# First two k tiles of two weight blocks ahead, gate rows in step, decay-rate steps later, 148 own columns

**Trace summary.** One profiled execution on the slowest core, in us unless ns is written; L12 is line 12 of the kernel. 1 busy time (PEld: TensorE's weight loads), 2 busy tenths in 40 slices (PEclk: granted clock), 3 DMA queues, 4 the chain that ended last, 5 costly groups with the idle time before them and its releaser, 6 DMA issues.

```text
span 741.2 us, 10441 instructions; the slowest of 8 cores (737.2 to 741.2 us)
## 1 busy us (share of the span) xinstructions
PE 717.0 (97%) x4369; PEld 639.4 (86%) x4369; DVE 422.8 (57%) x601; ACT 278.1 (38%) x338; POOL 17.6 (2%) x37
## 2 busy tenths in 40 slices
PE   6979999999999999999999999999999999999993
PEld 5867888877788898988989889898999999999992
DVE  3887998777788865828658286684742122110111
ACT  5818656555675532424324243242410121110010
POOL 0000000000010000000000000000100000000000
PEclk9998999999999999999999999999999999999997
DMA  8634443333432180450703405131488999997003
GB/s 253 204 112 121 121 108 96 92 105 93 141 67 86 58 169 29 123 103 29 169 29 116 110 29 124 44 100 44 101 261 239 331 331 328 330 320 250 1 1 33
DMA packets 29838, 100.12 MB, mean 135 GB/s; under 512 B 3864, under 2 KB 5936, under 8 KB 29792
## 3 DMA queue, kind: packets, MB, share of 16 engines
q1 hardware_dynamic: 28144, 94.81, 43.6%
q0 software_dynamic: 1648, 4.64, 3.9%
HBM read 97.73 MB, written 1.71 MB: 134 GB/s over the span
## 4 chain that ended last, share of the span: by engine, by line
PE 90%; DVE 2%; ACT 1%; issue 0%; DVEq 0%; ACTq 0%
PE ps L512 36%; PE ps L496 36%; PE ps L670 6%; PE ps L503 4%; PE ps L709 3%; PE ps L724 1%; PE ps L692 1%; PE ps L712 1%; PE ps L682 1%; PE ps L725 1%; PE ps L697 0%; DVE xc L1010 0%; PE ps L726 0%; DVE pre L1013 0%; ACT xc L770 0%
## 5 line engine op out<-in xcount | busy, mean ns | idle before, releaser
L496 PE MATMUL ps<-u,w_hi 128*128 128x512 f32 x736 | 199.6, 393 | 1.0 <-DVE w_lo L1013 0.8
L496 PEld LDWEIGHTS ps<-u,w_hi 128*128 128x128 f32 x736 | 136.6, 188 | 30.3 <-issue 1.8
L496 PE MATMUL ps<-u,w_lo 128*128 128x512 f32 x368 | 113.4, 389 | 0.0
L512 PEld LDWEIGHTS ps<-u_own,w_raw 128*128 128x128 f32 x640 | 82.7, 189 | 4.4 <-issue 3.8
L512 PE MATMUL ps<-u_own,w_raw 128*128 128x147 f32 x640 | 83.3, 288 | 0.0
L496 PEld LDWEIGHTS ps<-u,w_lo 128*128 128x128 f32 x368 | 69.1, 188 | 14.7
L1013 DVE TENSOR_TENSOR pre<-ps,rstd 128x1024 f32<-128x1024 f32 x23 | 28.1, 1223 | 63.0 <-PE ps L496 62.9
L1010 DVE SCALAR_TENSOR_TENSOR conv<-pre,small,conv 128x1024 f32<-128x1024 f32 x48 | 61.5, 1281 | 3.7 <-ACT conv L770 1.0
L770 ACT ACTIVATE conv<-pre,small 128x1024 f32<-128x1024 f32 x16 | 19.9, 1244 | 82.5 <-DVE pre L1013 82.5
L1013 DVE TENSOR_TENSOR w_lo<-w_raw,w_hi 128x1024 fp32r<-128x1024 f32 (+1 forms) x40 | 39.6, 1006 | 11.5 <-ACT w_hi L770 11.5
L770 ACT ACTIVATE pre<-conv 128x1024 f32<-128x1024 f32 x16 | 17.0, 1060 | 61.2 <-DVE xm_lo L1013 61.2
(11 more groups left out here) (214 smaller groups left out, 1179.3 us busy)
## 6 DMA issues: line engine op xcount, KB each, us to landing
w_raw<-in_w SPq DMA_DIRECT2D x101, 512.0 KB, 5.8
tail_p<-in_w SPq DMA_DIRECT2D x36, 512.0 KB, 14.7
tail_u<-in_w SPq DMA_DIRECT2D x16, 512.0 KB, 16.2
tail_s<-in_w SPq DMA_DIRECT2D x16, 512.0 KB, 13.8
x_raw<-in_x_t SPq DMA_DIRECT2D x8, 512.0 KB, 11.5
rb<-out_rows POOLq DMA_DIRECT2D x8, 221.5 KB, 6.0
c<-in_c POOLq DMA_DIRECT2D x8, 128.5 KB, 6.0
out_c<-cend POOLq DMA_DIRECT2D x8, 128.5 KB, 6.5
```

The source lines that it names most:

```text
L496: mm = nc.tensor.matmul(ps[:, bank + half, :], wp, xp[:, half * HALF:(half + 1) * HALF], start=(k == 0 and t == 0), stop=(k == len(pairs) ...
L512: mm = nc.tensor.matmul(out, w[:, k * P:(k + 1) * P], x(k), start=(first and k == 0), stop=(last and k == KB - 1))
```

**Timings so far.**

- time, median of 3: 743.17 us (743.06 to 744.08)
- profiled execution, time: 743.14 us
- its span (core 4, the slowest; cores 737.2 to 741.2): 741.2 us
- mean granted TensorE clock, core 4: 0.989
- TensorE matmul busy: 717.0 us (97%)
- VectorE / ScalarE busy: 422.8 us (57%) / 278.1 us (38%)
- chain that ended last: PE 90%, DVE 2%, ACT 1%
- PE waits, longest: 3.9 us before L503, for r_f

**Computes.**

```python
u = rmsnorm(x, norm_mix)
proj = u @ w_in                      # D_MODEL 1024 -> xr, gr, xm, zm, pi, pf, ga, gb
xr_c, conv_r_new = causal_conv(xr, conv_r, cw_r, cb_r)
h_seq, h_last = rglru(xr_c, h_r, wa, ba, wx, bx, lam)   # log_a = -8 * r * softplus(-lam)
y_a = h_seq * gelu(gr)
xm_c = silu(causal_conv(xm, conv_m, cw_m, cb_m)[0])
q, k, v = xm_c @ wq, xm_c @ wk, xm @ wv                 # per head, 8 heads
ig, lf = pi + b_if[:H_ML], log_sigmoid(pf + b_if[H_ML:])  # the gate rows
h_m, C, n, m = mlstm_chunkwise(q, k, v, ig, lf, C, n, m)
y_b = sigmoid(zm) * h_m
mix = sigmoid(ga) * (y_a @ wpa) + sigmoid(gb) * (y_b @ wpb)
x = x + mix @ w_out
h = relu(rmsnorm(x, norm_mlp) @ w_up)
x = x + (h * h) @ w_down                                # D_FF = 4096
```

**Change tried.** The first 256 columns (k tiles 0 and 1) of the chunks of xr 0 and of the gates are fetched by transfers of their own behind x tile 0, and rounded and split by themselves; the other 768 columns of both come behind x tile 2. TensorE's gate products run in the same k step as the first block's (before, they lagged by two k tiles). ScalarE copies the own columns of u between the tiles and loads the table of the square root ahead of the root. On VectorE the sum of the gate rows moves ahead of the taps of block 0, and fifteen small decay-rate steps move from before the reciprocal to behind the gate rows; TensorE waits for the sum of the gate rows, no longer for the scaled rows, before the first pair products. The own columns are 148, not 147.

```diff
--- before.py
+++ after.py
@@ -46,7 +46,7 @@
 FB = D_FF // P
 COLS = SEQ
 HALF = COLS // 2
-OWN = 147
+OWN = 148
 OWN0 = COLS - OWN
 Q_COLS = OWN + OWN % 2
 SAMPLE0 = COLS - DEC_SEQ
@@ -194,7 +194,7 @@
 ROWS_DVE, ROWS_ACT = 17, 9
 ROWS_EACH = 3
 ROWS_LAST = 1 + -(-(ROWS_DVE - 2) // ROWS_EACH)
-GATES_LAG = 2
+HEAD = 2 * P
 Y_PARTS = ((0, 3), (3, 6), (6, KB))
 C_STEPS = 16
 
@@ -314,6 +314,8 @@
 
 
     const_set, const_dve = sem("constants_set"), sem("conv_start_zeroed")
+    head_in = [sem(f"first_k_tiles_in{i}") for i in range(2)]
+    head_hi, head_lo = sem("first_k_tiles_hi"), sem("first_k_tiles_lo")
     gain_in, small_in, limits_in = sem("gain_in"), sem("small_in"), sem("limits_in")
     x_in = [sem(f"x_in{j}") for j in range(KB)]
     raw_in = [sem(f"raw_in{j}") for j in range(TAIL_SLOTS + 1)]
@@ -405,6 +407,9 @@
                     sp.wait_ge(lo_ok, split_done(name))
                 else:
                     sp.wait_ge(used, used_by(*name))
+            if i < 2:
+                sp.dma_start(raw_of(i)[:, HEAD:], w_d[i, :, HEAD:CHUNK]).then_inc(raw_ready(i)[0], 16)
+                return
             if i == TAIL0 + SLOTS:
                 sp.wait_ge(used, used_by("xm", 2 * KB - 1))
             if i == TAIL0 + SLOTS + U_SLOTS:
@@ -418,8 +423,12 @@
         sp.dma_start(small[:, S_GAIN:S_GAIN + KB], small_d[:, S_GAIN:S_GAIN + KB]).then_inc(gain_in, 16)
         for j in range(KB):
             sp.dma_start(x_raw[:, j, :], x_t[j]).then_inc(x_in[j], 16)
-            if j < 2:
-                weights(j)
+            if j == 0:
+                for i in range(2):
+                    sp.dma_start(raw_of(i)[:, 0:HEAD], w_d[i, :, 0:HEAD]).then_inc(head_in[i], 16)
+            if j == 2:
+                for i in range(2):
+                    weights(i)
         sp.dma_start(small[:, 0:S_GAIN], small_d[:, 0:S_GAIN]).then_inc(small_in, 16)
         sp.dma_start(small[:, S_GAIN + KB:], small_d[:, S_GAIN + KB:]).then_inc(small_in, 16)
         for i in range(2, CHUNKS):
@@ -560,16 +569,18 @@
             mm.then_inc(norm_mm, 1)
 
 
-        ready(("xr", 0))
         for k in range(KB):
+            if k == 0:
+                pe.wait_ge(head_lo, 1)
+            if k * P == HEAD:
+                ready(("xr", 0))
             mm = first_part(k)
             if k == KB - 1:
                 mm.then_inc(used, 1)
-            if k == GATES_LAG:
+            if k == 0:
+                pe.wait_ge(head_lo, 2)
+            if k * P == HEAD:
                 ready(("gates",))
-            if k >= GATES_LAG:
-                gates_part(k - GATES_LAG)
-        for k in range(KB - GATES_LAG, KB):
             mm = gates_part(k)
         mm.then_inc(used, 1)
 
@@ -599,7 +610,8 @@
             pe.wait_ge(taps_ok, TAIL * n + TAIL)
 
             if n == 0:
-                pe.wait_ge(gate_rows, 1)
+                pe.wait_ge(gate_lo, 1)
+                pe.wait_ge(gate_sum, 1)
                 pe.wait_ge(std_ok, 1)
             else:
                 pe.wait_ge(r_ok, n)
@@ -793,27 +805,40 @@
             act.wait_ge(x_in[j], 16)
             a(u_hi[:, j, :], x_raw[:, j, :], ACT.Copy, u_hi_ok, scale=gain(0, j))
 
+        def own_part(j):
+            a(u_own[:, j, :], x_raw[:, j, own], ACT.Copy, u_own_ok, scale=gain(0, j))
+
+        def first_hi(i, name, cols):
+            act.wait_ge(*((head_in[i], 16) if cols.start == 0 else raw_ready(i)))
+            a(hi_of(name)[:, cols], raw_of(i)[:, cols], ACT.Copy, head_hi if cols.start == 0 else hi_ok)
+
+        firsts = (("xr", 0), ("gates",))
         u_part(0)
-        w_hi_part(("xr", 0))
+        for i, name in enumerate(firsts):
+            first_hi(i, name, slice(0, HEAD))
         u_part(1)
-        w_hi_part(("gates",))
+        own_part(0)
         u_part(2)
         square(0)
+        for i, name in enumerate(firsts):
+            first_hi(i, name, slice(HEAD, CHUNK))
         for j in range(3, KB):
+            own_part(j - 2)
             u_part(j)
             square(j - 2)
         for j in range(KB - 2, KB):
+            own_part(j)
+        for j in range(KB - 2, KB):
             square(j)
-        for j in range(KB):
-            a(u_own[:, j, :], x_raw[:, j, own], ACT.Copy, u_own_ok, scale=gain(0, j))
+        w_hi_part(("xr", 1))
         act.wait_ge(small_in, 32)
-
+        act.wait_ge(c_dve, 1)
+        a(c8[:, 2, :], c8[:, 1, :], ACT.Exp, c_act, scale=-1.0)
         act.wait_ge(used, used_by("xr", 0))
         act.wait_ge(u_own_ok, KB)
         a(pre[:, TAIL:], long_a, ACT.Copy, first_out)
-        w_hi_part(("xr", 1))
-        act.wait_ge(c_dve, 1)
-        a(c8[:, 2, :], c8[:, 1, :], ACT.Exp, c_act, scale=-1.0)
+
+        nc.scalar.activation(warm[:], eps_c[:], ACT.Sqrt)
         act.wait_ge(norm_mm, 1)
         a(rstd[:], long_c, ACT.Sqrt, std_ok, scale=1.0 / D_MODEL, bias=eps_c[:, 0:1])
 
@@ -1015,11 +1040,7 @@
         def w_lo_part(name):
             dve.wait_ge(hi_ok, split_done(name))
             hi, lo, raw = hi_of(name), lo_of(name), raw_of(AT[name])
-            if name[0] == "gates":
-
-                half = lambda w: w.rearrange("p (k c) -> p k c", c=P)[:, :, P // 2:]
-                tt(half(hi), half(raw), half(hi.bitcast(F32)), ALU.subtract, lo_ok)
-            elif name[0] == "kqv":
+            if name[0] == "kqv":
                 for at, done in ((slice(4 * P, CHUNK), v_lo), (slice(0, 4 * P), lo_ok)):
                     tt(lo[:, at], raw[:, at], hi[:, at].bitcast(F32), ALU.subtract, done)
             else:
@@ -1059,13 +1080,27 @@
             dve.wait_ge(u_hi_ok, j + 1)
             stt(u_lo[:, j, :], x_raw[:, j, :], gain(0, j), u_hi[:, j, :].bitcast(F32), ALU.mult, ALU.subtract, u_lo_ok)
 
+        def first_lo(name, cols):
+            hi, lo, raw = hi_of(name), lo_of(name), raw_of(AT[name])
+            head = cols.start == 0
+            dve.wait_ge(*((head_hi, split_done(name)) if head else (hi_ok, split_done(name))))
+            if name[0] == "gates":
+
+                half = lambda w: w[:, cols].rearrange("p (k c) -> p k c", c=P)[:, :, P // 2:]
+                tt(half(hi), half(raw), half(hi.bitcast(F32)), ALU.subtract, head_lo if head else lo_ok)
+            else:
+                tt(lo[:, cols], raw[:, cols], hi[:, cols].bitcast(F32), ALU.subtract, head_lo if head else lo_ok)
+
+        firsts = (("xr", 0), ("gates",))
         dve.wait_ge(gain_in, 16)
         u_low(0)
-        w_lo_part(("xr", 0))
+        for name in firsts:
+            first_lo(name, slice(0, HEAD))
         u_low(1)
-        w_lo_part(("gates",))
         u_low(2)
         add_square(0)
+        for name in firsts:
+            first_lo(name, slice(HEAD, CHUNK))
         for j in range(3, KB):
             u_low(j)
             add_square(j - 2)
@@ -1074,10 +1109,6 @@
         for j in range(KB - 2, KB):
             add_square(j)
         w_lo_part(("xr", 1))
-        dve.wait_ge(c_act, 1)
-        for k in range(1, C_STEPS):
-            dve.wait_ge(c_dve, k)
-            rate_steps[k]().then_inc(c_dve, 1)
         dve.wait_ge(std_ok, 1)
         V.reciprocal(rstd[:], rstd[:]).then_inc(rstd_ok, 1)
 
@@ -1177,13 +1208,15 @@
                 xclo_ok)
 
         long_out(0, rg(0, 8, TAIL))
-        rg_taps(0)
-        dve.wait_ge(used, used_by("gates"))
-
         dve.wait_ge(gate_lo, 1)
         tt(r_F[:], long_b[0:32 + HEADS], r_F[:], ALU.add, gate_sum)
+        rg_taps(0)
         dve.wait_ge(gate_sum, 1)
         tt(r_f[:], r_F[:], rstd[0:32 + HEADS], ALU.mult, gate_rows)
+        dve.wait_ge(c_act, 1)
+        for k in range(1, C_STEPS):
+            dve.wait_ge(c_dve, k)
+            rate_steps[k]().then_inc(c_dve, 1)
         for n in range(KB):
 
             w_lo_part(a_name(n + 2))
```

**Predicted.** TensorE, busy 97% of the span, was taken as the bound. Gains of 1.9 (first block), 3.9 (wait) and 2.6 us (clock), gross 8.4, less 1.5 for waits and 1.2 for wider products, net 5.7: 737.5 us, range 735.2 to 740.8.

**Outcome.** Run time went down by 1.3%.

| | before | after |
|---|---|---|
| time, median of all four runs | 743.62 us | 734.10 us (lowest 733.27) |
| time, median of the three runs that the ratio uses | 743.17 us | 733.81 us |
| ratio, after to before | | 0.9874 (0.9859 to 0.9889) |
| profiled execution, time | 743.14 us | 733.27 us |
| span of its slowest core | 741.2 us | 731.1 us (core 7; cores 728.8 to 731.1) |

One run of four of each kernel fell in a slower state (839.1 and 792.9 us), so the ratio, here and in every experiment, is that of the fast runs. Here it stands for 9.4 us; 737.5 us was forecast, with a range down to 735.2 us.

What follows compares the result with a forecast made beforehand.

Steps and rivals of the forecast that it cites:

- TensorE no longer stops ahead of the first pair products: Before the first pair products: the 3.89 us wait for the scaled gate rows goes, and 2.6 us of low clock.
- a lag of VectorE: Stages after the first block: VectorE trails TensorE by 4 us more; some 1.5 us return as waits at the first head.
- the 148th column: Products over own columns: at most 0.83 ns on each of about 2,300 records, up to 1.9 us; 1.2 taken.
- The clock term: First eight pair products: they ran at half the granted clock, 6.2 us against 3.6 later; 2.6 us to gain.
- the reciprocal: VectorE, before the pair products: starts near 34.9 instead of 38.32 us, with decay-rate steps later and the mean square earlier.
- "about 3 us": VectorE, ahead of the reciprocal: length of the decay-rate steps it starts behind, which the change moves later.
- The first block: Start of the kernel: gate products fill early waits, so both blocks end near 29.8 instead of 31.7 us: 1.9 us.
- The one risk that had been named: Interleaved first block: waits lower the clock and VectorE's lag stalls several later stages, about 746 us; slower 0.03.

**Why the prediction was right about the direction and wrong about the size.**

The prediction was 737.5 us, 735.2 to 740.8; the kernel took 734.1 us. The main cause of the gain is the one that it named: TensorE no longer stops ahead of the first pair products, 5.8 of the 9.4 us. The terms that it gave as gains came to 7.7 us by the means of 8 cores, where it had 8.4. What failed is the 2.7 us that it took back: 1.5 us for a lag of VectorE and 1.2 us for the 148th column. Neither was paid. And the way behind the last matmul, which it had put at nothing, gave about 2 us.

- **Main cause: TensorE no longer stops ahead of the first pair products.** Forecast: 3.9 us of wait and 2.6 us of low clock. Measured over the 8 cores: 3.88 us from the mean square to these products (20.52 to 16.64 us) and 1.93 us in them (5.43 to 3.50). Together 5.8 of the 9.4 us. The clock term was read from one core whose eight records took 6.36 us; six of the other seven took 5.2 to 5.4.
- **Which part of the change does it.** The larger part is the order of the gate rows: two operations of 1.2 us stood between the taps and TensorE. That alone, put into the kernel before, gave 738.89 us against 743.37 (ratio 0.9940), 4.5 us: the wait fell from 3.9 to 1.4 us and the clock held. Taken out of the changed kernel it cost 3.1 us (737.01 us). The rest of the wait, about 1.4 us, is the reciprocal, which starts sooner after the mean square. It was forecast 3.4 us earlier, for the earlier mean square and for the decay-rate steps, "about 3 us", that would leave its front, and on the mean of 8 cores it did begin 3.3 us earlier (38.45 to 35.19 us). But only part of those 3 us could be had: before, on core 4, the root was ready at 36.73 us and the reciprocal began at 38.32, 1.6 us later. (The root itself did not come sooner: it is ready 3.03 us after the start of the mean square on core 4 in both kernels, so loading its table ahead gained nothing there.) And in the changed kernel the steps have room in front all the same: ScalarE rounds xr 1 earlier, VectorE makes its low part at 32.2 instead of 34.2 us and then waits 2.62 us for the root. With the steps alone put back there the time was 733.61 us, unchanged (ratio to the kernel before 0.9876, the changed kernel 0.9874). Either move may make the room; neither was tried alone.
- **The first block, forecast 1.9 us: 1.92 us on the mean.** The mean square starts at 32.12 instead of 34.04 us, on the latest core 2.3 us earlier (35.29 to 33.00). It comes the way that was forecast: the last low part of u ends as before (27.65 us against 27.55 on the mean), and the mean square follows it after 4.5 instead of 6.5 us, since the gate products are no longer left over. On the one core that I had read, core 4, it is only 0.7 (33.70 to 32.98): there ScalarE squared x tile 0 and only then, at 14.96 us, took up the rest of the two weight chunks, and the last low part came 1.1 us later than before. With the whole first block put back the kernel took 736.56 us, 2.3 us more by the ratios, but in that run the third x tile also came some 2 us late on three cores, for a reason that is not shown.
- **The clock in the first block, left out of the sum.** With the whole first block fetched and split at once, the granted clock fell under 0.9 in a 4 us window between 8 and 24 us on 2, 5 and 7 of 8 cores in three profiled executions; with its first two k tiles ahead, on 1, 0, 1, 2 and 0 of 8 in five. The one risk that had been named, that waits inside the interleaved block bring the clock down, came true on core 1 of the changed kernel (0.60 from 12 to 16 us), and its mean square at 32.38 us was not the latest. What the share is worth in the time was not separated.
- **VectorE's lag, forecast to give 1.5 us back: nothing.** The low part of the next chunk did come 4 us later against TensorE's stages, as forecast (at 54.15 us, 1.0 us after the own products began, where before it was 3.0 us ahead). But VectorE's waits for the long blocks fell only from 63.0 to 59.3 us, so the lag came out of idle time; by the last low part of the first head (227.00 us after, 234.24 before) it had won 7.2 us of TensorE's 7.65. TensorE's wait for the weights' low part behind it is 0.8 us as before.
- **148 columns, forecast to cost 1.2 us: they save about 1.9 us, 0.26 of it on TensorE and the rest in the store.** The group of 640 records took 83.3 us at either width. With 147 columns put back the long stretch to the last matmul was 668.26 us, against 668.00 with 148, and the kernel took 735.84 us. The rest is behind the last matmul: with rows of y of 588 bytes the last store landed after 7.5 us on the mean of 8 cores, with rows of 592 after 5.5. With 147 columns computed and y stored in rows of 148 the kernel took 733.61 us, so it is the store. I had priced only the engine that is busy 97% of the span and not looked behind its last instruction, where 12.35 us remained.
- **The sum.** By the means, 7.97 us are gained to the last matmul and 1.98 us behind it, 9.95 us in this pair of profiled executions; the ratio gives 9.4.

Why a column has no price can be read from rows of the kernel before, as an estimate: the eight pair records of 512 columns take 3.43 us up to the start of the next group (77.57 to 81.00 us), 0.84 ns a column, so 147 columns would need 123 ns, and the records took 130. The loads of the weights, one for each record, take about as long as that, 129 ns (busy us, mean ns of one | idle before):

```profile
L512 PEld LDWEIGHTS ps<-u_own,w_raw 128*128 128x128 f32 x640 | 82.7, 189 | 4.4 <-issue 3.8
```

That they set the pace was not tested.

On the clock, core 4 of the kernel before by microseconds (length, PE busy, number, granted clock, DMA share, GB/s):

```profile
52.00:53.00 1.00, 0.00 (x0) 1.00 0.00 0
53.00:54.00 1.00, 0.00 (x0) 0.50 0.00 0
...
60.00:61.00 1.00, 1.00 (x6) 1.00 0.00 0
```

It is 1.00 (2.4 GHz) up to 53 us, then 0.50 (1.2 GHz), when TensorE had stood idle for some 2.5 us, and 1.00 again from 60 us, when it had worked since 54.4. By the Trainium skill, TensorE: Matmul & The Clock Gate, "What's actually happening", a gate lets through half of the pulses when the engine has been idle and its windows run freely, so that the moment of a transition depends on where it falls; the trace agrees: with the same wait of 2.4 us the clock fell on four cores and held on four.

On the store: by the Trainium skill, DMA: Bandwidth & Descriptors, "How a descriptor splits into AXI transactions", a beat carries 32 bytes, and by an estimate from that page 588 and 592 bytes that start on a 256-byte boundary both need 19 beats. That would make the two alike; here, on core 4, they took 98 and 59 ns a packet, and the measurement decides. Why the 588-byte rows are slow stays open: only these two lengths were tried, and row length and row start changed together. The length is not all of it either: in the run with the first block put back, rows of 592 bytes landed after 3.3 us on core 3 and 7.9 us on core 6.

**What to carry to other kernels.**

Before a wait is put down to the work ahead of it on one engine, ask what the next operation would wait for once that work is moved: here it was the root for all but 1.6 of the 3 us of decay-rate steps, and the larger part of the stop was the two operations on the gate rows, which TensorE did not need scaled. A stop of a few microseconds can be worth more than its length, because the clock may fall with it; cutting one from 3.9 to 1.4 us brought 4.5 us. Read all the cores: the first block gained 0.7 us on one and 1.9 on the mean. And look behind the last matmul: with the same arithmetic over 147 columns, storing y in rows of 592 instead of 588 bytes took the kernel from 735.84 to 733.61 us, some 2 us.

**What the runs showed of the hardware that I had not expected.**

- A store from SBUF to DRAM in rows of 588 bytes took longer than one in rows of 592, with all cores storing at about the same time: 8.2 against 5.7 us to land on core 4, and 98 against 59 ns of engine time per packet. When only the padding of y differs, the DMA engines are busy for 39 against 29% of 11 us and the last store lands after 7.0 against 5.4 us, on the mean of 8 cores. Cores of one run differ as much: with 588 bytes the share was 22.9% on one core and 59.5% on another.
- Float32 matmuls over 147 columns were no faster than over 148: 83.3 us for 640 records at both, and 0.26 us more over the whole long stretch, with 0.03 us of it in each long block of the loop (10.92 against 10.89 us), whose own width did not change. What couples the two was not tried.
- After a wait of 1.3 to 1.4 us the clock held on all 8 cores, after 2.35 to 2.47 us it fell on four of eight, after 3.8 to 3.9 us on all seven that waited so long; core 2, which waited 2.36 us in the kernel before, fell too. A fallen clock cost 1.5 to 2.9 us over the eight pair records (5.18 to 6.56 us against 3.67).
